# Two-layer gMLP/Fourier and attention backbone on 8 cores: x of two token groups ahead of w_in, modulation turned block by block

### Which function is being tuned?

```python
shift, scale, gate = adaln(c[:, None, :], ada_w[0], ada_b[0])   # silu(c) @ ada_w + ada_b, in three parts
h = rms_norm(x, norm_g[0]) * (1.0 + scale) + shift
y = mixer_ab(h, w_in_ab[0], v_norm_g[0], spatial_w[0], spatial_b[0], w_out_ab[0])
x = x + gate * y
# the context tokens go through the same mixer; layer 1 is windowed attention on x; then a final rms_norm

def mixer_ab(h, w_in, v_g, s_w, s_b, w_out):
    z = h @ w_in                                     # (4096, 1024) @ (1024, 2560)
    u, v, g_a, x_b, g_b = jnp.split(z, [512, 1024, 1536, 2048], axis=-1)
    v = layer_norm(v, v_g)                           # in chunks of 128 tokens, 4 heads of 128
    sv = jnp.einsum('bnphc,hqp->bnqhc', v, s_w) + s_b.T[:, :, None]
    y_a = u * sv * jax.nn.silu(g_a)
    f = jnp.real(jnp.fft.fft2(xb, axes=(1, 3), norm='ortho'))   # x_b in 4 groups of 128
    y_b = f * jax.nn.silu(g_b)
    return jnp.concatenate([y_a, y_b], axis=-1) @ w_out
```

### What was edited?

Of the first two token groups, x tiles 0 to 3 are loaded between modulation blocks 3 and 4, and tiles 4 to 7 behind block 7, where they were behind four of the five w_in blocks before. The first w_in block is issued after modulation block 7 and x tile 6; before, it was issued after modulation block 5. The spatial weights, v_norm_g and the spatial bias are loaded after x tile 7 instead of after tile 3. TensorE turns each modulation block into columns after the next block's product instead of all eight at the end, and turns group 0's x ahead of modulation block 6. Half of group 0's eviction goes to ScalarE. Groups 0 and 1 then go through w_in together: eight x_b products, eight g_b products, then v, g_a, u and mix of group 0 and of group 1; the blocks are loaded in the order x_b, g_b, v, g_a, u. For this the x_b and g_b stores have seven buffers in the first eight products, in the space of xd and Arow1. x tiles 8 to 11 are loaded behind the gate weights and the context. The side work keeps its place by number of products. The semaphores of a few later loads and stores are shared out anew.

```diff
+    ar_at = (M.at + 31) // 32 * 32
...
+    b, a = Map(nc, ar_at, 4096), Map(nc, xd_at, 4096)
+    xbo += [b.t("xbo%d" % i, [128, 512], BF16) for i in range(3, 7)]
+    sgo += [a.t("sgo%d" % i, [128, 512], BF16) for i in range(3, 7)]
+    out_slot = lambda i: i % 7 if i < 8 else i % 3
+    out_prev = lambda i: max([j for j in range(i) if out_slot(j) == out_slot(i)], default=None)
...
-        main = []
-        for m in range(8):
+        main = [("norm", 4)]
+        for j in range(5, 8):
+            main += [("norm", j), ("nx", j - 1)]
+        main += [("nx", 7)] + [("turn", (1, h)) for h in range(4)] + [("xb", j) for j in range(8)]
+        main += [("gb", (m, j)) for m in range(2) for j in range(4)] + [("swT", 0)]
+        for m in range(2):
             for j in range(4):
-                main += [("xb", 4 * m + j)] + ([("norm", 4 * m + 4 + j)] if 0 < m < 7 else [])
+                main += [("v", 4 * m + j)] + ([("norm", 8 + j)] if m else [])
+                main += ([("vc", 4 * m + j - 1)] if j else []) + ([("nx", 7 + j)] if m and j else [])
+            for h in range(4):
+                main += ([("nx", 11)] if m and h == 0 else []) + ([("turn", (2, h))] if m else []) + [("ga", (m, h)), ("u", (m, h))]
+                main += [("vc", 4 * m + 3)] if h == 0 else [("mix", (m, h - 1))]
+            main.append(("mix", (m, 3)))
+        for m in range(2, 8):
             for j in range(4):
-                main += [("v", 4 * m + j), ("gb", (m, j))]
+                t = 4 * m + 4 + j
+                main += [("xb", 4 * m + j)] + ([("norm", t)] + ([("nx", t - 1)] if j else []) if m < 7 else [])
+            for j in range(4):
+                main += ([("nx", 4 * m + 7)] if m < 7 and j == 0 else []) + [("v", 4 * m + j), ("gb", (m, j)), ("vc", 4 * m + j)]
             for h in range(4):
-                main += [("norm", 4 + j) for j in (2 * h, 2 * h + 1)] if m == 0 and h < 2 else []
-                main += ([("turn", (m + 1, h))] if 0 < m < 7 else []) + [("ga", (m, h)), ("u", (m, h))]
-                main += [("turn", (1, j)) for j in (2 * h - 4, 2 * h - 3)] if m == 0 and h >= 2 else []
+                main += ([("turn", (m + 1, h))] if m < 7 else []) + [("ga", (m, h)), ("u", (m, h))]
                 main += [("mix", (m, h - 1))] if h else []
             main.append(("mix", (m, 3)))
-        out, at = [("norm", t) for t in range(4)] + [("turn", (0, h)) for h in range(4)], 0
-        for part, lo, hi in ((gates, 25, 31), (part1, 40, 113), (part2, 122, 197), (part3, 197, 200), (part4, 232, 246)):
-            out += main[at:lo]
+        work = [i for i, s_ in enumerate(main) if s_[0] not in ("norm", "nx", "vc", "turn", "swT")]
+        out, at = [("norm", t) for t in range(4)], 0
+        for part, lo, hi in ((gates, 16, 22), (part1, 28, 83), (part2, 91, 148), (part3, 148, 150), (part4, 174, 184)):
+            out += main[at:work[lo]]
             for i in range(lo, hi):
-                out.append(main[i])
+                out += main[work[i]:work[i + 1]]
                 out += part[(i - lo) * len(part) // (hi - lo):(i - lo + 1) * len(part) // (hi - lo)]
-            at = hi
+            at = work[hi]
         return out + main[at:]
...
-    WIN0 = (3, 1, 4, 2, 0)
+    WIN0 = (3, 4, 1, 2, 0)
...
+        def modT_of(l, mod, cbs, bank=None):
+            if 0 in cbs:
+                modT_z.append(take(("modT", l)) if bank is None else P.take(("modT", l), bank))
+                e.wait_ge(P.free[modT_z[-1][0]], modT_z[-1][1])
+                e.wait_ge(*C.at("sell", 0))
+            z, n = modT_z[-1]
+            for cb in cbs:
+                e.wait_ge(*P.emptied(("ada", l, cb)))
+                for ch in (2 * cb, 2 * cb + 1):
+                    i = e.matmul(out=P.f[z][:, 2 * ch:2 * ch + 2], lhsT=mod[:, ch * 128:(ch + 1) * 128], rhs=sel[:, 256:258],
+                                 start=True, stop=True)
+            if 7 in cbs:
+                i.then_inc(P.full[z], 1)
...
+        ring[0] = 0
         for cb in range(8):
-            ada(0, cb)
-        modT_of(0, mod0)
-        z, n = take("swT")
-        e.wait_ge(*C.at("consp", 3))
-        e.wait_ge(P.free[z], n)
-        for h in range(4):
-            i = e.transpose(out=P.f[z][:, h * 128:(h + 1) * 128], in_=swf[:, h * 128:(h + 1) * 128], identity=identF[:])
-        i.then_inc(P.full[z], 1)
-        e.wait_ge(*C.at("identB", 0))
+            if cb == 6:
+                e.wait_ge(*C.at("identB", 0))
+                for j in range(4):
+                    e.wait_ge(*C.at("xn", j))
+                for kp in range(4):
+                    turn_pair(("turn", 0, kp), 4, xn, (2 * kp, 2 * kp + 1), 512, (4, 5, 6, 7))
+            ada(0, cb, (0, 1))
+            if cb > 0:
+                modT_of(0, mod0, (cb - 1,), 2)
+        modT_of(0, mod0, (7,), 2)
+        ring[:] = [0, 0, 0]
 
 
         for w, k in S1:
-            if w == "turn":
+            if w == "swT":
+                z, n = take("swT")
+                e.wait_ge(*C.at("consp", 3))
+                e.wait_ge(P.free[z], n)
+                for h in range(4):
+                    i = e.transpose(out=P.f[z][:, h * 128:(h + 1) * 128], in_=swf[:, h * 128:(h + 1) * 128], identity=identF[:])
+                i.then_inc(P.full[z], 1)
...
+            if (w, k) == ("norm", 4):
+                for kp in (2, 3):
+                    z, n = P.of(("turn", 0, kp))
+                    e.wait_ge(*C.at("mods", (0, 0)))
+                    e.wait_ge(*P.filled(("turn", 0, kp)))
+                    for i, kk in enumerate((2 * kp, 2 * kp + 1)):
+                        o = e.activation(out=hT[0][:, kk, :], in_=P.b[z][:, i * 512:(i + 1) * 512], func=AF.Identity,
+                                         scale=AB[0][:, 0, kk:kk + 1], bias=AB[0][:, 0, 8 + kk:9 + kk])
+                    o.then_inc(P.free[z], 1)
...
-                if k >= 3:
-                    e.wait_ge(*C.at("stx", k - 3))
+                if out_prev(k) is not None:
+                    e.wait_ge(*C.at("stx", out_prev(k)))
                 e.wait_ge(*P.filled((w, k)))
-                e.copy(out=xbo[k % 3][:], in_=P.f[z][:]).then_inc(P.free[z], 1)
+                e.copy(out=xbo[out_slot(k)][:], in_=P.f[z][:]).then_inc(P.free[z], 1)
                 e.wait_ge(*P.emptied((w, k)))
-                e.dma_start(out=d_xb.ap()[k * 128:(k + 1) * 128, :], in_=xbo[k % 3][:]).then_inc(*C.landed("stx", k, k % 3))
+                e.dma_start(out=d_xb.ap()[k * 128:(k + 1) * 128, :], in_=xbo[out_slot(k)][:]).then_inc(*C.landed("stx", k, out_slot(k)))
             elif w == "gb":
                 i = 4 * k[0] + k[1]
-                if i >= 3:
-                    e.wait_ge(*C.at("sts", i - 3))
-                silu((w,) + k, sgo[i % 3], 512)
+                if out_prev(i) is not None:
+                    e.wait_ge(*C.at("sts", out_prev(i)))
+                silu((w,) + k, sgo[out_slot(i)], 512)
                 e.wait_ge(*P.emptied((w,) + k))
-                e.dma_start(out=d_sgb.ap()[:, k[1], k[0] * 512:(k[0] + 1) * 512], in_=sgo[i % 3][:]).then_inc(*C.landed("sts", i, i % 3))
+                e.dma_start(out=d_sgb.ap()[:, k[1], k[0] * 512:(k[0] + 1) * 512], in_=sgo[out_slot(i)][:]).then_inc(*C.landed("sts", i, out_slot(i)))
...
+                    for i in range(3, 7):
+                        e.wait_ge(*C.at("sts", i))
...
-            if cb >= 4:
-                norm(cb - 4)
+            if cb in (4, 5):
+                norm(2 * cb - 8)
+                norm(2 * cb - 7)
         modT_of(0)
-        z, n = P.of("swT")
-        e.wait_ge(*P.filled("swT"))
-        e.tensor_copy(out=ap(swT, 0, [[1, 512]]), in_=P.f[z][:]).then_inc(P.free[z], 1)
-        n_v = 0
+        for kp in (0, 1):
+            turned(("turn", 0, kp), 0, 0, hT[0], (2 * kp, 2 * kp + 1), 512)
         for w, k in S1:
-            if w == "norm":
-                if 4 < k < 8 or k > 8 and k % 4 > 0:
-                    norm(k - 1)
-                if k == 7:
-                    norm(7)
+            if w == "nx":
+                norm(k)
+            elif w == "swT":
+                z, n = P.of("swT")
+                e.wait_ge(*P.filled("swT"))
+                e.tensor_copy(out=ap(swT, 0, [[1, 512]]), in_=P.f[z][:]).then_inc(P.free[z], 1)
             elif w == "turn":
                 m, kp = k
                 if m >= 2:
                     e.wait_ge(*P.filled(("u", m - 2, 3)))
                 turned((w,) + k, 0, 0, hT[m % 2], (2 * kp, 2 * kp + 1), 512)
             elif w == "v":
-                m, j = k // 4, k % 4
-                if j == 0 and 0 < m < 7:
-                    norm(4 * m + 7)
                 if k >= 2:
                     e.wait_ge(*P.emptied(("v", k - 2)))
                 stats((w, k), (w, k), st6[k % 2])
-            elif w == "gb":
-                m, j = k
-                t = 4 * m + j
-                if m >= 1:
-                    e.wait_ge(*P.filled(("mix", m - 1, 3)))
-                centred(("v", t), ("v", t), st6[t % 2], vh[j])
```

(110 more changed lines are left out.)

### What does the profiler show before the change?

One profiled execution on the slowest core, in us unless ns is written; L12 is line 12 of the kernel. 1 busy time (PEld: TensorE's weight loads), 2 busy tenths in 40 slices (PEclk: granted clock), 3 DMA queues, 4 the chain that ended last, 5 costly groups with the idle time before them and its releaser, 6 DMA issues.

```text
span 1220.3 us, 27822 instructions; the slowest of 8 cores (1211.9 to 1220.3 us)
## 1 busy us (share of the span) xinstructions
PE 1118.3 (92%) x8728; PEld 547.2 (45%) x8728; DVE 791.7 (65%) x1413; ACT 551.6 (45%) x764; POOL 405.5 (33%) x512
## 2 busy tenths in 40 slices
PE   2697999997999997789999999999999999999985
PEld 0443454543445546534444444444444444444442
DVE  0224446553454445557787888888888888888874
ACT  1013331312312126326646656566566656656673
POOL 0213145621445210024334333333333333333332
PEclk9998999998998997999999999999999999999998
DMA  8996624437582975633352544445263434525222
GB/s 261 212 211 194 212 62 147 126 131 265 158 277 64 177 188 202 229 95 53 98 133 66 132 98 113 101 103 128 68 141 88 126 89 109 122 69 123 52 73 70
DMA packets 172236, 163.68 MB, mean 134 GB/s; under 512 B 116672, under 2 KB 150976, under 8 KB 166336
## 3 DMA queue, kind: packets, MB, share of 16 engines
q1 hardware_dynamic: 160864, 141.95, 43.0%
q0 software_dynamic: 2016, 11.57, 5.9%
q10 hardware_dynamic: 9216, 8.39, 2.1%
HBM read 112.62 MB, written 33.55 MB: 120 GB/s over the span
## 4 chain that ended last, share of the span: by engine, by line
PE 80%; DMA 7%; issue 4%; DVE 3%; SPq 2%; POOL 2%; ACT 1%; ACTq 0%; DVEq 0%; POOLq 0%
PE p L770 23%; PE p L549 12%; PE p L819 9%; PE p L760 8%; PE p L541 7%; PE p L789 7%; PE p L809 6%; DMA xb_scratch<-s_xbo 2%; DMA s_awst<-ada_w 2%; PE p L516 1%; PE p L562 1%; PE p L525 1%; PE p L722 1%; DMA sgb_scratch<-s_sgo 1%; DMA s_yTg<-yT_scratch 1%
## 5 line engine op out<-in xcount | busy, mean ns | idle before, releaser
L950 ACT ACTIVATE s_PT<-p 128x1024 bf16<-128x1024 f32 x316 | 307.8, 1020 | 124.4 <-PE p L789 124.4
L770 PE MATMUL p<-s_winc,s_hTl 128*128 128x512 bf16 x1280 | 292.7, 380 | 0.2 <-DVE s_hTl L1187 0.2
L770 PEld LDWEIGHTS p<-s_winc,s_hTl 128*128 128x128 bf16 x1280 | 117.5, 98 | 166.7 <-issue 38.0
L549 PE MATMUL p<-s_hT,s_win 128*128 128x512 bf16 x768 | 177.1, 379 | 2.6 <-ACT s_sga L828 1.5
L1220 DVE TENSOR_TENSOR s_PT<-s_PT,s_maskb 128x1024 bf16<-128x1024 bf16 x124 | 124.6, 1005 | 30.5 <-ACT s_PT L950 30.2
L541 PE MATMUL p<-s_win,s_hT 128*128 128x512 bf16 x512 | 124.7, 395 | 7.5 <-DVE s_hT L992 4.7
L1370 POOL TENSOR_TENSOR s_qr<-s_ra,s_rb 128x512 bf16<-128x512 f32 x64 | 90.3, 1411 | 94.1 <-DVE s_rb L1206 94.0
L819 PE MATMUL p<-s_wo,s_ogT 128*128 128x512 bf16 x512 | 117.6, 383 | 3.8 <-DMA s_ogT<-s_og 3.6
L760 PE MATMUL p<-s_wout,s_yTg 128*128 128x512 bf16 x480 | 114.4, 384 | 5.5 <-DMA s_yTg<-yT_scratch 5.5
L1381 POOL TENSOR_TENSOR s_og<-s_on,s_sgl 128x512 bf16<-128x512 f32 x64 | 85.4, 1335 | 100.2 <-DVE s_on L1241 99.5
L549 PEld LDWEIGHTS p<-s_hT,s_win 128*128 128x128 bf16 x768 | 73.4, 98 | 90.2 <-issue 9.0
(11 more groups left out here) (156 smaller groups left out, 1545.9 us busy)
## 6 DMA issues: line engine op xcount, KB each, us to landing
s_xt<-x SPq DMA_DIRECT2D x32, 512.0 KB, 6.8
s_x1t<-x SPq DMA_DIRECT2D x32, 512.0 KB, 4.3
out<-s_x1t SPq DMA_DIRECT2D x32, 512.0 KB, 2.9
s_awst<-ada_w SPq DMA_DIRECT2D x12, 1024.0 KB, 12.5
s_awstl<-ada_w SPq DMA_DIRECT2D x12, 1024.0 KB, 8.2
s_yTg<-yT_scratch SPq DMA_DIRECT2D x15, 512.0 KB, 4.6
s_win<-w_in_ab POOLq DMA_DIRECT2D x5, 1024.0 KB, 16.2
s_winc<-w_in_c POOLq DMA_DIRECT2D x5, 1024.0 KB, 24.8
```

The source lines that it names most:

```text
L549: i = e.matmul(out=P.f[z][:, 0:nt], lhsT=win[:, blk, k, c * 128:(c + 1) * 128], rhs=h[:, k, :], start=k == 0, stop=k == 7)
L770: i = e.matmul(out=P.f[z][:], lhsT=hT1[k % 2][:, kk, :], rhs=winc[:, blk, kk, :], start=kk == 0, stop=kk == 7)
L950: e.activation(out=PT[i % NP][:], in_=ap(P.f[z], 0, [[1, 1024]]), func=AF.Exp, scale=0.125).then_inc(P.free[z], 1)
```

### What were the times without the change?

| | |
|---|---|
| time before, median of 3 | 1223.8 us (1223.23 the lowest) |
| the profiled execution: time, span | 1222.25 us, 1220.3 us |
| TensorE busy | 1118.3 us (92%) |
| VectorE, ScalarE, GpSimd busy | 65%, 45%, 33% |
| chain that ended last | TensorE 80%, DMA 7%, issue 4% |
| TensorE busy in 0-20, 20-40, 40-60 us | 6.72, 4.88, 13.62 us |
| DMA share in 0-20, 20-40, 40-60, 60-80 us | 0.85, 0.97, 0.93, 1.01 |

### What was predicted before the run?

The prediction took the first 120 us to be bound first by transfers, then by a nearly full TensorE. Earlier start 9 us plus removed stop 9 us, less 6 us for low clock and late x, gave 12 us: 1211 us, range 1201 to 1222.

### What happened to the run time?

The kernel now needs 0.75% more time.

| | before | after |
|---|---|---|
| time, median of 11 runs | 1223.98 us | 1234.97 us |
| the profiled execution: time, span | 1222.25 us, 1220.3 us | 1235.08 us, 1233.1 us |
| first w_in product, profiled core | 63.25 us | 60.63 us |
| first w_in product, median of the 8 cores | 61.7 us | 60.5 us |
| start of the Fourier stage, median of the 8 cores | 457.8 us | 465.4 us |

The ratio of after to before is 1.0075, 95% interval [1.0059, 1.0091]: 9 us slower. The forecast was 1211 us, 1201 to 1222. A median over all runs includes disturbed ones, which the ratios leave out; where the two differ, the text goes by the ratio.

The account below looks back on a forecast made before the run.

Parts of the forecast that it names:

- a gain of 12 us: Whole kernel: 9 us from the earlier start plus 9 from the stop between groups, less 6 given back.
- a shorter front carries to the end nearly one for one: First 120 us: time saved ahead of the nearly full TensorE should shorten the whole kernel almost equally.
- the spatial weights' load held SyncE for 5.62 us ahead of modulation blocks 4 to 7: Front: issuing this load delayed SyncE 5.62 us before those blocks; the change takes it off the path.
- modulation block 7 lands near 40 us instead of 47: Front: block 7 lands near 40 us, leaving only an eighth of the 6.96 us of modulation turning behind it.
- the first w_in block is issued near 45 us and lands near 54: Front: issued after block 7 and x tile 6, near 45 us, it lands near 54 us and sets the start.
- TensorE starts with w_in 9 us earlier: Start of the w_in projections, 63.25 us before: 9 us earlier, set by the first w_in block.
- the stop between the two groups goes, for 9 us: Between groups: idle of 2.75 and 3.21 us and 40 matmuls in 11.66 instead of 8.79 us go, 9 us in all.
- late x of group 2 costs 3 us: At group 2: x arriving late gives back 3 us of the gain.
- a low clock after the wait for w_in costs 3 us: Start of w_in: TensorE's low clock after waiting gives back 3 us of the gain.
- late x and a slow first w_in block: Strongest slower way: w_in block takes some 17 us, start at 62 us, group 2's x stops TensorE 8 us more: 1229 us.

Follow-up runs that it names:

- the best variant: Changed kernel plus eighth g_b buffer, fourth y_a buffer, group 2's norms in group 0's heads, x tiles 8 to 11 before gate weights: ratio 0.9937, about 1217 us.

### Why was the prediction wrong?

The forecast was a gain of 12 us; the kernel became 9 us slower. The main cause of the slower time is one wait. The changed kernel makes eight g_b products in a row with seven store buffers; the first store took 28.6 us, and TensorE stood still for 11.4 us. With an eighth buffer alone the kernel took 1226.6 us, a ratio of 1.002 [0.9997, 1.0044] to the kernel before, against 1.0075 [1.0059, 1.0091] for the changed kernel: about 7 of the 9 us. With seven buffers, but SyncE's next 7 MB (gate weights, x tiles 8 to 11, context) held until that store had landed, the stop was 2.2 us and the ratio 1.0043 [1.0013, 1.0073]. So the store was slow because its queue, with eight x_b stores ahead of it, shared the DMA engines, with the w_in blocks (without the 7 MB it still took 18.6 us) and then with those 7 MB.

Point by point:

- That a shorter front carries to the end nearly one for one: it held roughly. The Fourier stage started 7.6 us later on the median core and the kernel ended 9 us later; in the best variant it started 10.8 us earlier and the kernel ended 8 us earlier. Part of the difference stands behind the start of the Fourier stage, which took 758.5 us to the end before, 762.9 in the changed kernel and 760.0 in that variant.
- That the spatial weights' load held SyncE for 5.62 us ahead of modulation blocks 4 to 7: a misreading. That row is the issue of v_norm_g; the issue of the spatial weights took 0.58 us. The change moves both, and block 7 was issued at 26.99 us instead of 28.12.
- That modulation block 7 lands near 40 us instead of 47, with an eighth of the turning behind it: it held. It landed at 41.2 us, TensorE took it up at 43.64 us without waiting for it, and 0.58 us of turning stayed.
- That the first w_in block is issued near 45 us and lands near 54: it held: issued at 46.64 us, landed 9.2 us later, at 55.8.
- That TensorE starts with w_in 9 us earlier: wrong: 2.6 us on the profiled core, 1.2 us on the median one. The 9 us were counted from 63.25 us, the latest start of the eight cores before (median 61.7), and the forecast ended the front at the landing of the block and h of group 0. The step list puts norm and turn of group 1 ahead of the first product, and ScalarE evicts half of group 0 (46.87 to 49.65 us, so that h of group 0 was ready at 49.65 and not near 46) before it squares tiles 4 to 7. The last of them was normed at 56.4 us, the turn began at 56.66 us, the product at 60.63 us, 4.8 us after the block had landed. The x tiles were not late.
- That the stop between the two groups goes, for 9 us: the old one went, but a longer one took its place: 11.4 us on the g_b store. The sum had no term for the stores. The trace of the kernel before showed the sign: under the w_in blocks a store of x_b took 13.3 us. The pairing puts sixteen stores, 2 MB, in one row beside the w_in blocks. In the chain of the kernel before:

```profile
65.89 13.31 DMA xb_scratch<-s_xbo
```

- That late x of group 2 costs 3 us: too small, and another cause. The wait was 10.3 us, and its chain ran through the norms of tiles 8 to 11, which stood between layer-norm steps and the context's norms, from 132 to 149 us. With the g_b stop gone it was 16.5 us, as a y_a store of 16.8 us behind the 7 MB now held GpSimd. A fourth y_a buffer made it 11.9 us (ratio 0.9973 [0.9949, 0.9997]); with the norms also moved ahead and x of group 2 loaded first it was gone (ratio 0.9937 [0.9909, 0.9965]). To begin the gates and the context later, in the changed kernel, cut the wait to 6.9 us and left the time as it was (ratio 1.0077 [1.0047, 1.0108]).
- That a low clock after the wait for w_in costs 3 us: less there, but paid more often: the first 64 matmuls took 15.07 us instead of 13.98, the 32 behind the 11.4 us stop 9.91 instead of 7.07, the eight behind the 10.3 us stop 3.41 us instead of 1.89, 5.5 us in all.

The forecast named late x and a slow first w_in block as the way to a slower time; the way it took, a ring of store buffers that runs dry, was not among them. The order of products is sound for TensorE: with eight g_b buffers, four y_a buffers and the norms out of the way it ran about 8 us faster than the kernel before. Of the forecast 12 us some 4 are missing there; the start, which gained 1 to 3 us instead of 9, is more than enough to hold them. A variant with group 1's turn behind the first products was not run, nor one with fewer x_b stores ahead of the g_b stores.

### What carries over to other kernels?

When products are regrouped so that one kind of output comes in one row, the ring of its store buffers must hold for the landing time of a store in that stretch, not for its usual one, or have a buffer for each product of the row: seven buffers at one product per 1.73 us cover 12 us, and the store took 28.6. An eighth was enough here only because the row has eight products. Look up what transfers run beside it, and whether a burst that is issued to keep the queues full stands in front of a small store that an engine waits for, in another queue or in its own. And after one such wait is removed, look where the in-order engines (here GpSimd at y_a, ScalarE at the context) meet the same burst next.

### What did the runs show of the hardware?

- Queues that competed here got like numbers of packets, not of bytes. From 98 to 108 us SyncE's queue moved 475 packets and 2.73 MB, ScalarE's 470 packets and 0.43 MB; from 88 to 97 us GpSimd's 417 and ScalarE's 416. The stores of 1 KB rows so got an eighth of the engines' time beside that load. The Trainium skill, "DMA: Bandwidth & Descriptors", section "Queues, rings and completion order", says that each DMA engine goes round between the queue rows with work, a packet at a time. By that rule the numbers of packets match, and the trace agrees. With SyncE's 7 MB held back and GpSimd's queue nearly empty from 94 us, ScalarE's queue moved 1417 packets and 1.29 MB in 9 us.
- Both standstills of some 10 us cost more than their length. After the change the granted clock of the stretch of products behind the g_b stop is 0.70, that is in part the lower level of 1.2 GHz, where the same 32 matmuls without the stop run at the upper one, 2.4 GHz (windows of the changed kernel, then of the one with eight buffers; stretch, us in all, busy of PE, PEld, DVE, ACT and POOL, granted clock, DMA share, GB/s):

```profile
108.24:118.00 9.76, 9.76 (x33) 3.79 (x34) 1.41 (x2) 1.19 (x2) 0.00 (x0) 0.70 0.98 337
```

```profile
96.60:103.60 7.00, 7.00 (x36) 3.20 (x35) 3.60 (x6) 1.20 (x2) 1.44 (x4) 1.00 1.00 331
```

The stop of 11.4 us so cost about 14 us on TensorE. The Trainium skill, "TensorE: Matmul & The Clock Gate", section "What's actually happening", has these two clocks, the lower one after idleness; the trace agrees.
